# Attention with five single score banks in a ring and two banks for transposed probabilities

**Trace summary.** How to read it: one execution, slowest core, us unless ns; L and a number is a source line. 1 busy time by engine, 2 the same in 40 slices (tenths; PEclk the granted TensorE clock), 3 DMA queues, 4 the chain that set the end, 5 groups by cost and what they waited for, 6 DMA issues and landing times. The chain is left out here.

```text
span 2201.9 us, 40314 instructions
## 1 busy us (share of the span) xinstructions
PE 2063.3 (94%) x12803; PEld 1717.3 (78%) x12804; DVE 1326.5 (60%) x2454; ACT 1155.1 (52%) x2477; POOL 801.2 (36%) x994
## 2 busy tenths in 40 slices
PE   5999999978989999998999969999999999999995
PEld 4888888866767677776888758888888888878884
DVE  5333333328777787873565649757777767685761
ACT  4111111107877787883333247656666657675661
POOL 0111111113645554442223234444444444353442
PEclk9999999998999999999999979999999999999997
DMA  7333333246254332313544469989989978998962
GB/s 216 96 99 97 97 97 97 89 118 192 79 163 125 92 99 79 84 39 121 181 154 143 165 214 360 361 285 301 290 265 313 353 246 285 352 346 245 297 199 66
DMA packets 319221, 412.87 MB, mean 188 GB/s; under 512 B 28161, under 2 KB 231553, under 8 KB 319105
## 3 DMA queue, kind: packets, MB, share of 16 engines
q1 hardware_dynamic: 288192, 343.02, 47.3%
q0 software_dynamic: 29280, 67.99, 12.0%
q10 hardware_dynamic: 1648, 0.59, 0.1%
HBM read 336.49 MB, written 110.94 MB: 203 GB/s over the span
## 5 line engine op out<-in xcount | busy, mean ns | idle before, releaser
L612 ACT ACTIVATE prob<-score,nmax 128x512 f32<-128x512 f32 (+3 forms) x472 | 268.3, 578 | 37.3 <-DVE nmax L768 36.1
L62 PE MATMUL proj<-w_in_lo,n1T_hi 128*128 128x512 f32 (+1 forms) x640 | 245.7, 384 | 15.1 <-DVE w_in_lo L260 15.1
L768 DVE TENSOR_REDUCE nmax<-score 128x2 f32<-128x1024 f32 (+3 forms) x236 | 213.5, 908 | 62.3 <-PE score L802 33.0
L63 PE MATMUL proj<-w_in_hi,n1T_lo 128*128 128x512 f32 (+1 forms) x640 | 240.1, 375 | 0.0
L64 PE MATMUL proj<-w_in_hi,n1T_hi 128*128 128x512 f32 (+1 forms) x640 | 239.7, 375 | 0.0
L676 POOL TENSOR_SCALAR prob<-prob,scale,lam 128x512 f32<-128x512 f32 (+3 forms) x172 | 152.0, 894 | 183.3 <-DVE scale L748 164.1
L1729 DVE TENSOR_TENSOR wg_lo<-raw_pieces,wg_hi 128x1024 fp32r<-128x1024 f32 x124 | 147.8, 1221 | 104.6 <-ACT wg_hi L1694 103.8
L64 PE MATMUL u_ps<-wu_hi,xT_hi 128*128 128x256 f32 x752 | 210.1, 279 | 0.0
L62 PE MATMUL u_ps<-wu_lo,xT_hi 128*128 128x256 f32 x752 | 209.9, 279 | 0.0
L63 PE MATMUL u_ps<-wu_hi,xT_lo 128*128 128x256 f32 x752 | 209.9, 279 | 0.0
L337 POOL TENSOR_TENSOR roped<-roped,cosx 128x512 f32<-128x512 f32 x64 | 70.2, 1097 | 275.0 <-DVE roped L303 275.0
(11 more groups left out here) (243 smaller groups left out, 5294.2 us busy)
## 6 DMA issues: line engine op xcount, KB each, us to landing
raw_pieces<-in_w_down SPq DMA_DIRECT2D x64, 1024.0 KB
raw_pieces<-in_w_gate SPq DMA_DIRECT2D x62, 1024.0 KB
raw_pieces<-in_w_up SPq DMA_DIRECT2D x62, 1024.0 KB
qk_scratch<-qkT SPq DMA_DIRECT2D x96, 256.0 KB, 2.3
x_sb<-in_x SPq DMA_DIRECT2D x16, 512.0 KB, 4.3
h<-in_x SPq DMA_DIRECT2D x16, 512.0 KB
acc_scratch<-h SPq DMA_DIRECT2D x16, 512.0 KB, 3.1
n_scratch<-n SPq DMA_DIRECT2D x16, 512.0 KB
```

Of the source, the lines that this page charges most:

```text
L62: pe.matmul(out, hi, w_lo, start=first, stop=False)
L63: pe.matmul(out, lo, w_hi, start=False, stop=False)
L612: act.activation(prob[:, n % RING, c, 0:w], score[:, n % BUFS, c, 0:w], ACT.Exp, bias=nmax[:, c, n:n + 1], accum_out=part[:, c, n:n + 1]). ...
L768: dve.tensor_reduce(nmax[:, :, n:n + 1], score[:, n % BUFS, :, 0:w], AX.X, ALU.max, negate=True).then_inc(max_ready, 1)
```

**Timings so far.**

| | before |
|---|---|
| median of 3 runs | 2207.47 us (2202.26 to 2211.13) |
| profiled execution | 2203.74 us, its span 2201.9 us |
| TensorE (PE) busy | 2063.3 us, 94% of the span |
| VectorE (DVE) busy | 1326.5 us, 60% |
| ScalarE (ACT) busy | 1155.1 us, 52% |
| GpSimd (POOL) busy | 801.2 us, 36% |
| granted TensorE clock, mean | 0.973 |

**Computes.**

```python
def diff_attention(q, k, v, lam, subln_g, lambda_init):      # 4 heads, c = 0, 1 of 64 channels, v of 128
    def block(args):                                         # 16 blocks of 128 queries
        s = jnp.einsum('bqhcd,bkhcd->bhcqk', qblk, k) * scale
        p = jax.nn.softmax(jnp.where(causal, s, NEG), axis=-1)
        a = p[:, :, 0] - lam * p[:, :, 1]
        return jnp.einsum('bhqk,bkhd->bqhd', a, v)
...
def swa_sink_attention(q, k, v, sinks):                      # 8 query heads, 2 kv heads, window 128
    s = jnp.einsum('bnqkgd,bnjkd->bnkgqj', qb, kw) * scale   # each block sees itself and the one before it
    p = jax.nn.softmax(jnp.concatenate([where(valid, s, NEG), sink], axis=-1), axis=-1)[..., :-1]
    o = jnp.einsum('bnkgqj,bnjkd->bnqkgd', p, vw)
```

**Modification.** The scores get five single banks in place of three pairs. Step n takes banks 2n and 2n+1 modulo 5, the lower for c = 0, and TensorE waits until the last exponential that read either bank is done. Where the two banks are not neighbours, which is one step in five, VectorE takes the maxima in two instructions. The eighth bank goes to the transposes, which now alternate between two. In a pair of steps TensorE makes both transposes first and then both products with v.

```diff
-    BUFS = 3
+    BANKS = 5
...
+    BANK = [sorted((2 * n % BANKS, (2 * n + 1) % BANKS)) for n in range(N)]
+    EXPS = [(n, c) for n in range(N) for c in range(2)]
+    EMPTIED = [max([e + 1 for e, (k, c) in enumerate(EXPS[:2 * n]) if BANK[k][c] in BANK[n]] + [0]) for n in range(N)]
...
-        score = ps("score", [P, BUFS, 2, CHUNK])
-        aT_ps = ps("aT_ps", [P, CHUNK])
+        score = ps("score", [P, BANKS, CHUNK])
+        aT_ps = ps("aT_ps", [P, 2, CHUNK])
...
-                        act.copy(aT[:, u % 2, 0:w], aT_ps[:, 0:w]).then_inc(aT_ready, 1)
+                        act.copy(aT[:, u % 2, 0:w], aT_ps[:, u % 2, 0:w]).then_inc(aT_ready, 1)
...
-                        dve.tensor_reduce(nmax[:, :, n:n + 1], score[:, n % BUFS, :, 0:w], AX.X, ALU.max,
-                                          negate=True).then_inc(max_ready, 1)
+                        low, high = BANK[n]
+                        if high > low + 1:
+                            dve.tensor_reduce(nmax[:, 0, n:n + 1], score[:, low, 0:w], AX.X, ALU.max, negate=True)
+                            dve.tensor_reduce(nmax[:, 1, n:n + 1], score[:, high, 0:w], AX.X, ALU.max,
+                                              negate=True).then_inc(max_ready, 1)
+                        else:
+                            dve.tensor_reduce(nmax[:, :, n:n + 1], score[:, low:high + 1, 0:w], AX.X, ALU.max,
+                                              negate=True).then_inc(max_ready, 1)
...
-                    pe.wait_ge(score_free, 2 * n + 2)
+                    if EMPTIED[n]:
+                        pe.wait_ge(score_free, EMPTIED[n])
...
-                    pe.wait_ge(aT_ready, u + 1)
+                    if u > 0:
+                        pe.wait_ge(aT_ready, u)
...
                     for n in (pair, pair + 1):
                         if 0 <= n - LAG < N:
                             turn(n - LAG)
+                    for n in (pair, pair + 1):
                         if 0 <= n - LAG - 1 < N:
                             times_v(n - LAG - 1)
```

More of the change, by code:

```diff
@@ L601, in _ @@
             def _(act):
-                act.sem_inc(score_free, 2 * BUFS)
                 act.sem_inc(aT_ready, 1)
@@ L611, in exp @@
                     w = STEPS[n][4]
-                    act.activation(prob[:, n % RING, c, 0:w], score[:, n % BUFS, c, 0:w], ACT.Exp,
+                    act.activation(prob[:, n % RING, c, 0:w], score[:, BANK[n][c], 0:w], ACT.Exp,
                                    bias=nmax[:, c, n:n + 1], accum_out=part[:, c, n:n + 1]).then_inc(score_free, 1)
@@ L728, in row_scale @@
                         dve.wait_ge(fac_ready, LONG.index(m) + 1)
-                    dve.wait_ge(score_free, 2 * b + 2 * BUFS)
+                    dve.wait_ge(score_free, 2 * b)
                     if m not in LONG:
@@ L774, in _ @@
             def _(pe):
-                spin(pe, aT_ps[:, 0:P], ident[:, :], 40)
+                spin(pe, aT_ps[:, 0, 0:P], ident[:, :], 40)
                 pe.sem_inc(a_turned, RING)
@@ L797, in scores @@
                             rows = slice(c * HD, (c + 1) * HD)
-                            mm = pe.matmul(score[:, n % BUFS, c, 0:w], q[a][rows, :], k[b][rows, :], start=(a == 1),
+                            mm = pe.matmul(score[:, BANK[n][c], 0:w], q[a][rows, :], k[b][rows, :], start=(a == 1),
                                            stop=(a == b and masked == 3))
@@ L801, in scores @@
                         for c in range(2):
-                            mm = pe.matmul(score[:, n % BUFS, c, w - (3 - masked) * P:w], masks[:, 0, :],
+                            mm = pe.matmul(score[:, BANK[n][c], w - (3 - masked) * P:w], masks[:, 0, :],
                                            masks[:, masked:3, :], start=False, stop=True)
@@ L814, in turn @@
                         pe.wait_ge(scaled, u + 1)
-                    pe.wait_ge(aT_ready, u + 1)
+                    if u > 0:
+                        pe.wait_ge(aT_ready, u)
                     for n, (c, b) in enumerate(blocks(u)):
-                        mm = pe.transpose(aT_ps[:, n * P:(n + 1) * P], prob[:, u % RING, c, b * P:(b + 1) * P], ident[:, :])
+                        mm = pe.transpose(aT_ps[:, u % 2, n * P:(n + 1) * P], prob[:, u % RING, c, b * P:(b + 1) * P], ident[:, :])
                     mm.then_inc(a_turned, 1)
```

**Estimate beforehand.** The prediction took TensorE to bound the attention stage. It summed 9 us gained from the second transpose bank and 15 us lost to the shorter score ring to about 6 us more: 2213 us, between 2194 and 2238.

**Effect.** Run time went up by 1.9%.

The changed kernel takes 2247.15 us (median of 4 runs, 2244.67 to 2250.17), beside 2206.95 us for the kernel before on the same chip. The ratio is 1.0186, with a 95% interval of 1.0167 to 1.0205: slower by about 40 us.

The account below looks back on a forecast made before the run.

Parts of the forecast that it names:

- TensorE bounds the stage, and only its idle time can move: Attention stage: TensorE is busy 486.7 of 519.0 us, its matrix products stay, so only its 32.3 us idle can move.
- The shorter ring costs about 15 us: Score banks: waiting for exponentials of n-2 instead of n-3 stalls 20 to 25 of 80 rows about 0.7 us each.
- the price of the old ring: Score banks before the change: the old ring was said to cost already 5.9 us in 24 waits.
- the maximum that it called that of the previous step: Row end in the trace: VectorE's maximum starting late, at 705.60, before an exponential from 706.32, making a 0.7 us stall.
- The second transpose bank gives 9 us: Transposes: waits for the copy emptying the single bank, 13.0 us in 43 waits, can be removed; 9 us counted as gained.
- the strongest way to the other side: Earlier copies pull exponentials forward, the shorter ring hardly ever binds, and all 13.0 us of transpose waits go: 2194 us.
- The split maximum is small: VectorE's maxima: splitting them was called a small cost, as that engine has 132 us to spare.
- The new order of transposes and products costs a little: Pair order: transposing together asks for the second probabilities earlier, where 9.3 us are already waited; called a small cost.

**Why the prediction was wrong.**

**The main cause.** The kernel's scores of step n used to wait for the last exponential of step n-3. With five banks they wait for the first exponential of step n-2, and in one step of five for its second. For the second step of a pair, n-2 is the second step of the pair before, whose exponentials ScalarE often has not finished when TensorE comes to these scores. With nothing changed in the kernel but this wait, all six banks in place, it took 2240.1 us beside 2212.3 (1.0139), of the 1.0186 that the whole change costs. With the wait at the second scores of each pair alone the ratio was 1.0151; at the first scores alone it was 0.9996. After the change TensorE sat 49.0 us before scores for exponentials, in 73 waits, where it had sat 4.8 us in 4. Of the 49.0 us, 42.6 stand before second scores.

**TensorE bounds the stage, and only its idle time can move: right in the main.** Its busy time from first scores to last product was 479.9 us before and 480.4 after, while the stretch grew from 509.6 to 550.2 us. But busy time is not fixed. With the wait alone changed it was 489.3 us, 9.3 more for the same instructions. The prediction also had no term for the clock: TensorE ran at the lower of its two levels for 27.3 us of the stretch before and for 44.4 us after, by estimate about 8 us of work made longer.

**The shorter ring costs about 15 us: the step that failed.** The prediction took one late exponential from the trace, with a stall of about 0.7 us, and supposed that 20 to 25 of the 80 rows meet one. The size was right: 49.0 us in 73 waits is 0.67 us each. The number was about three times too small, and it could be counted in the trace of the kernel before. There the start of each step's scores can be set beside the end of the exponential that five banks make them wait for. The exponential ends later in 78 steps, which lie in 56 rows, by 49.7 us in all; 67 of these steps, with 44.8 us, are second steps of a pair. Of the 73 waits of the changed kernel 61 fall on these steps.

In one step of five the scores wait for the second exponential, and this case had no price of its own in the prediction. It is the dearest: second steps of this kind are a tenth of all steps, and 23.6 of the 49.0 us stand before them, in 22 waits. ScalarE's program has the copy of a finished row between the two exponentials of a step. The prediction also read rows of the weight load (5.9 us in 24 waits for exponentials) as the price of the old ring; the waits of the matmuls themselves are the 4.8 us in 4. And the maximum that it called that of the previous step is that of two steps back; its stall comes out the same.

A late exponential could delay TensorE once and be made up for, if ScalarE then ran on time. It does not, and so the delays add up: the second scores wait for an exponential, the transposes stand behind those scores, and ScalarE takes the copy of a transpose before its next exponential. ScalarE's wait for transposes grew from 82.5 to 123.8 us in the same stretch, while its exponentials waited less for VectorE's maxima, 25.1 us in place of 36.1. When the transposes of the changed kernel were put ahead of the second scores, the waits of scores for exponentials fell from 49.0 to 7.8 us. The time fell only to a ratio of 1.0110, because the transposes then waited 25.9 us for VectorE, where it had been 3.5. So the order of TensorE's work carries a part of the loss, and changing it in this way gives back 0.76 of the 1.86 per cent. How much of that is the loop, and how much the longer time that ScalarE then has before the second scores, is not shown.

**The second transpose bank gives 9 us: wrong.** Its wait did go, 13.0 us in 43 waits, all of them. The gain did not come. With the old order and five score banks the kernel took 2245.6 us with two transpose banks and 2246.7 us with one. With two, TensorE had 10.3 us fewer waits for the copy, 7.5 us more for exponentials and 9.0 us more for the output bank. The Trainium skill, "Perfetto Trace Analysis", section "Optimizing Tensor Performance", advises that independent groups of matmuls rotate through different PSUM banks, so that emptying one bank overlaps the next group. The wait for the copy did vanish as that says, and the runs add that this is worth nothing while the next wait on the same engine ends no earlier. Whether the second bank would pay beside six score banks was not tried, as eight banks do not hold both.

**Earlier copies would pull the exponentials forward (the strongest way to the other side): wrong.** The transposes stand behind the scores that wait, and ScalarE waited for them 123.8 us in place of 82.5.

**The split maximum is small, put at nothing because VectorE has time to spare: not shown.** The five banks with split maxima took 2246.7 us (1.0159), their wait alone with six banks and whole maxima 2240.1 (1.0139). The difference of 6.6 us, known to about 5 us either way, has the layout of the banks in it as well as the split.

**The new order of transposes and products costs a little: neither shown nor ruled out.** The changed kernel stood at 1.0186 and the same kernel with the order of before at 1.0155, but on different occasions and with intervals that overlap. Their traces differ the same way: 550.2 and 544.0 us from first scores to last product, with 49.0 and 43.8 us of waits for exponentials.

**What to carry to other kernels.**

Before a buffer is taken from a ring that shows almost no waits, do not judge by the waits. For every use of the ring, not for one, set the start of the work that will wait beside the end of the work that will free its buffer, and add up where the end is later; here that gave 49.7 us, beside 49.0 us of waits measured. Keep apart the uses that wait for different things. Then follow the new release point round: which instruction frees the buffer, what that engine does before it in its own order, and whether any of that waits for work that stands behind the new wait on the first engine. If it does, the delays add up. The cheapest test is to keep all buffers and only tighten the wait, at one place of the schedule at a time. A wait taken off the bounding engine is a gain only if the next wait on that engine does not end at the same moment as before.

**What the runs showed that was not expected.**

Half of the places at which the tighter wait stands cost nothing. The same tighter rule gave 1.0151 at the second step of each pair and 0.9996 at the first, though both skip just as far ahead in the list of steps. The trace of the kernel before has the reason: at first steps the exponential that is now waited for ends after the start of the scores only 11 times, by 4.9 us in all, at second steps 67 times, by 44.8 us. From a pair's first scores to the next pair's first scores TensorE has enough work to cover ScalarE's exponentials for the first step, and from second to second scores often not for the second step, whose exponentials ScalarE takes after those of the first.
